# Which chunks GpSimd splits, and when VectorE prepares B, in a dense feed-forward stage

### What does this kernel compute?

```python
def swiglu(x, wg, wu, wd):
    return (jax.nn.silu(x @ wg) * (x @ wu)) @ wd
...
for layer in range(DEPTH):
    hn = rmsnorm(x, norm_mix[layer])
    z = hn @ w_in[layer]
    ya, hr, hi = s5_mixer(ua, ...)      # uses B, scaled by powers of the state matrix
    yb, vn = sgu_mixer(ub, vb, ...)
    x = x + concat(rmsnorm(ya), rmsnorm(yb)) @ w_out[layer]
    hn2 = rmsnorm(x, norm_ffn[layer])
    f = swiglu(hn2, ...) if layer % 2 == 0 else moe_swiglu(hn2, ...)
    x = x + f
```

### What does the change do?

GpSimd now subtracts two of every seven chunks, those in split buffers 3 and 5 (chunks 1, 6, 8, 13, 15, and so on to 64, 19 in all), where it had chunks 1 and 6 alone. The eight pieces of B stand after other chunks, all of them in the second half's gate, up and narrow chunks.

```diff
-POOL_LOWS = (1, 6)
+POOL_SLOTS = (3, 5)
 
 ANGLE_AT = (20, 24, 30)
 
-B_AT = (31, 33, 45, 66, 67, 68, 69, 70)
+B_AT = (41, 44, 45, 48, 49, 52, 53, 56)
 B_LOAD = 14
 ROT_AT = (33, 37, 42, 46, 51)
...
 def by_pool(n):
-    return n in POOL_LOWS
+    return (n + SHIFT) % NSPLIT in POOL_SLOTS
```

### Where does the old version spend its time?

The page is one execution under the profiler, slowest core; times in us unless marked ns, Lnnn a source line. Parts: engine busy times, 40 slices in busy tenths (PEclk is TensorE's granted clock), DMA queues, the critical chain, the costliest instruction groups (busy, mean ns, idle before and its releaser), DMA issues.

```text
span 844.3 us, 13782 instructions
## 1 busy us (share of the span) xinstructions
PE 812.2 (96%) x5080; PEld 631.9 (75%) x5080; DVE 556.5 (66%) x1023; ACT 400.9 (47%) x608; POOL 173.2 (21%) x165
## 2 busy tenths in 40 slices
PE   9999899999999999999999999998999998999994
PEld 7488679999999999758777887886866342865322
DVE  8999576567956666578762999699845131963115
ACT  7885454464334440486431686866642021750102
POOL 3811131000700001352211005324214000141003
PEclk9999999999999999999999899999999999999999
DMA  9603625646465421740500598987999999999992
GB/s 299 207 1 114 248 89 184 178 144 175 138 189 164 149 80 50 231 127 4 207 1 1 230 421 332 362 293 272 377 385 398 422 419 422 420 414 422 421 412 109
DMA packets 89474, 200.77 MB, mean 238 GB/s; under 512 B 26256, under 2 KB 48032, under 8 KB 89408
## 3 DMA queue, kind: packets, MB, share of 16 engines
q1 hardware_dynamic: 88480, 198.86, 64.4%
q10 hardware_dynamic: 576, 0.59, 0.2%
q0 software_dynamic: 352, 0.44, 0.2%
HBM read 198.25 MB, written 1.61 MB: 237 GB/s over the span
## 4 chain that ended last, share of the span: by engine, by line
PE 70%; DVE 9%; DMA 8%; SPq 5%; issue 3%; ACT 3%; POOL 1%; DVEq 0%; POOLq 0%; ACTq 0%
PE ps L1336 8%; PE ps L1335 8%; PE ps L1337 7%; PE ps L1539 6%; SPq L771 5%; DMA wraw_d<-in_moe_w_gate 4%; PE ps L1345 4%; PE ps L1429 4%; PE ps L1651 4%; PE ps L1652 4%; PE ps L1654 4%; PE ps L1667 3%; PE ps L1794 2%; PE ps L1795 2%; PE ps L1798 2%
## 5 line engine op out<-in xcount | busy, mean ns | idle before, releaser
L1335 PE MATMUL ps<-Md,split_u 128*128 128x288 f32 (+2 forms) x304 | 89.7, 295 | 0.2 <-DVE rs_sg L1851 0.2
L1337 PE MATMUL ps<-Md,split_u 128*128 128x288 f32 (+2 forms) x304 | 89.1, 293 | 0.0
L1851 DVE TENSOR_TENSOR xb<-xb,ps 128x288 f32<-128x288 f32 x80 | 33.3, 449 | 60.5 <-PE ps L1539 26.6
L1851 DVE TENSOR_TENSOR split_u<-raw,split_u 128x1024 fp32r<-128x1024 f32 (+2 forms) x37 | 45.7, 1249 | 21.7 <-ACT split_u L1006 21.6
L831 POOL TENSOR_TENSOR wrnd_g<-wraw_g,wrnd_g 128x1024 fp32r<-128x1024 f32 (+1 forms) x6 | 20.7, 3446 | 178.3 <-ACT wrnd_g L1012 178.3
L1851 DVE TENSOR_TENSOR wrnd_d<-wraw_d,wrnd_d 128x1376 fp32r<-128x1376 f32 (+2 forms) x20 | 34.1, 1728 | 35.0 <-ACT wrnd_d L1012 34.9
L1335 PEld LDWEIGHTS ps<-Md,split_u 128*128 128x128 f32 (+2 forms) x304 | 56.8, 187 | 0.4 <-issue 0.4
L1336 PE MATMUL ps<-hbr,split_u 128*128 128x288 f32 (+1 forms) x192 | 57.1, 297 | 0.0
L1337 PEld LDWEIGHTS ps<-Md,split_u 128*128 128x128 f32 (+2 forms) x304 | 56.9, 187 | 0.0
L1851 DVE TENSOR_TENSOR wrnd_g<-wraw_g,wrnd_g 128x1376 fp32r<-128x1376 f32 (+2 forms) x31 | 48.2, 1573 | 12.5 <-ACT wrnd_g L1012 12.2
L1851 DVE TENSOR_TENSOR wrnd_u<-wraw_u,wrnd_u 128x1376 fp32r<-128x1376 f32 (+2 forms) x34 | 56.3, 1684 | 0.0
(11 more groups left out here) (472 smaller groups left out, 2110.3 us busy)
## 6 DMA issues: line engine op xcount, KB each, us to landing
wraw_g<-in_moe_w_gate SPq DMA_DIRECT2D x31, 688.0 KB, 10.2
wraw_u<-in_moe_w_up SPq DMA_DIRECT2D x29, 688.0 KB, 16.9
wraw_d<-in_moe_w_gate SPq DMA_DIRECT2D x22, 688.0 KB, 10.0
wraw_g<-in_moe_w_down SPq DMA_DIRECT2D x28, 512.0 KB, 14.7
wraw_u<-in_moe_w_down SPq DMA_DIRECT2D x28, 512.0 KB, 12.9
raw<-in_ffn_w_gate SPq DMA_DIRECT2D x20, 512.0 KB, 4.2
raw<-in_ffn_w_up SPq DMA_DIRECT2D x20, 512.0 KB, 4.3
raw<-in_ffn_w_down SPq DMA_DIRECT2D x20, 512.0 KB, 4.2
```

What stands on the lines that cost most here:

```text
L1335: pe.matmul(out, w_hi, x_hi, start=start, stop=False)
L1337: return pe.matmul(out, w_lo, x_hi, start=False, stop=stop)
L1851: return dve.tensor_tensor(o, a, b, op)
```

### What were the times without the change?

| | |
|---|---|
| time, median of 3 runs (all) | 846.5 us (845.92 to 848.41) |
| profiled execution, its own time | 846.5 us |
| its span | 844.3 us |
| busy TensorE, matmuls | 812.2 us (96%) |
| busy VectorE | 556.5 us (66%) |
| busy ScalarE | 400.9 us (47%) |
| busy GpSimd | 173.2 us (21%) |

### Faster or slower?

Change in run time: +1.1%.

The kernel became slower: 855.15 us, median of 4 runs (853.4 to 857.51), against 846.21 us for the kernel before on the same chip. The ratio is 1.011, 95% interval 1.0086 to 1.0136. The forecast was 847.0 us, range 844.8 to 851.0.

What follows compares the result with a forecast made beforehand. The prediction took TensorE to bound the dense feed-forward stage, with at most 0.4 us to win and VectorE's added work fitting, so the stage's end would not move: no measurable change, 847.0 us, range 844.8 to 851.0.

Steps and rivals of the forecast that it cites:

- TensorE bounds the stage: Dense feed-forward stage: TensorE busy for 219.60 of 220.00 us, so taking work off VectorE wins 0.4 us at most.
- VectorE's work comes to 41.0 us in a stretch of 52 us: Second half's gate and up chunks: 31.42 + 15.75 for B pieces - 6.15 taken by GpSimd = 41.0 us, which fits.
- The buffers cover a lag of up to 19 us: Dense stage: buffers cover up to six chunks, some 19 us; only lag left when down chunks begin would show.
- The way to slower: Second half's 52 us: five collisions add 11 us, TensorE stands some 5 us, 851 us; slower by over 0.3%: chance 0.26.

### Why was the prediction wrong?

The main cause: the eight B pieces, moved among the gate and up chunks of the second half, filled VectorE there until the last full hidden product came late, and TensorE had nothing else to do. With the B pieces moved alone, GpSimd's share as before, the kernel took 853.15 us and the dense feed-forward stage was 6.35 us longer, of the 9.02 us of the whole change. With GpSimd's new share alone, the B pieces in their old places, the kernel took 845.18 us, no more than before.

- **TensorE bounds the stage, so at most 0.4 us can be won.** This held in the stage: with GpSimd's share alone it was 0.45 us shorter. The forecast named only one of the two waits of 0.2 us that make up the 0.4 us.
- **VectorE's work comes to 41.0 us in a stretch of 52 us, so it fits.** This step failed. The busy time of that stretch (240 to 292 us) came out near, at 41.89 us, but by luck: it holds the lengthening of operations that ran beside GpSimd's, and lacks work that slid out of the stretch, as the last B piece, which ran at 303 us, 11 us behind its end. (That piece follows chunk 56, a down chunk, and not one of gate, up and narrow.) With the B pieces moved alone the same sum, without GpSimd's share, gives 31.42 + 15.75 = 47.2 us, and 40.67 us were measured. And an engine that takes its work in order also spends time waiting in the middle of it. In each of four hidden products VectorE waits 1.70 us for ScalarE to round a chunk, when the subtraction is its own, and 0.75 us for the rounded product; 4 x 2.45 = 9.8 us were counted as room. In the kernel before, its waits outside the products came to 7.4 us from the first of these products to the last full one, and six more B pieces there need some 13.5 us. With the B pieces alone VectorE had, besides 0.19 us more inside each product, no other wait left, and the last full product came 5.2 us late. When half of the same pieces were put into the 1.70 us waits, the kernel took 846.36 us and TensorE's waits in the stage were back at the 0.4 us of the kernel before: that shows it was the waits.
- **The buffers cover a lag of up to 19 us, so most of a lag would be hidden.** This step failed as well. The seven buffers cover late subtractions: in the stage of the changed kernel TensorE waited for none. The last full hidden product has no such cover. Only two narrow chunks lie between the matmuls that feed it and the first down chunk, which sums into the part of `ps` that the product reads and so waits for it; in the kernel before the product had some 0.8 us to spare (6.11 us from its start to that of the down chunk, of which 5.28 are needed). Lateness beyond that was time in which TensorE stood: after the change the product was 8.8 us late, and TensorE stood for 7.1 us at it and for 0.9 us at an earlier product; with the last two B pieces taken out from ahead of it, it was 4.4 us late, and TensorE stood for 2.7 and 0.9 us.
- **The way to slower: collisions between VectorE and GpSimd fill the stretch, 851 us.** The forecast named the place where TensorE would stand, but took the smaller cause for the cause. With GpSimd's share alone a product's operation still took 2.44 us and not 0.76, and nothing was lost, since VectorE had the time to spare. On top of the B pieces, GpSimd's new share added 217.87 - 215.20 = 2.7 us to the stage: that is what the collisions cost beyond what the subtractions taken off VectorE gave back. It came from the rotations: GpSimd now took its subtractions in order between them, each waiting for its chunk, so the later steps ran beside the B pieces and no longer ahead of them. With the rotations moved back ahead of the B pieces, the changed kernel took 851.49 us, and its stage was that of the B pieces alone.
- **No term for the clock.** After the stall of 7.1 us matmuls started 0.24 us apart and not 0.13, TensorE's lower level of 1.2 GHz against 2.4, with a granted clock of 0.77 over 15 us. Some thirteen of them did, so 13 x 0.108 = 1.4 us more were lost; TensorE's busy time in the stage rose by as much, from 208.45 to 209.84 us for the same 1567 matmuls. With the stall of 7.1 us and the one of 0.9 us, less the 0.4 us of waits that the stage had before, that makes the 9.0 us.

The Trainium skill, page "SBUF — State Buffer", section "Who interferes with whom", states that VectorE and GpSimd share a pair of ports that acts as an exclusive lock, that a VectorE operation with two SBUF inputs contends with a GpSimd operation that reads SBUF, and that the order of issue decides which of the two blocks. The trace agrees: a VectorE operation of 0.76 us began at 297.58 us, 0.58 us into one of GpSimd's that ended at 299.42, and itself ended at 300.03 us.

### What carries over to other kernels?

Before work is moved into an engine's idle time, split that time: what is left at the end, waiting for the bottleneck, is room; a wait in the middle of an ordered sequence is not, unless the new work is put into that very wait. Then find the result whose place the bottleneck needs next, with little work between: lateness there is paid almost in full, while deep buffers elsewhere say nothing about it. And giving an engine new work with waits also delays what stands behind it in its order, which may then run beside something that it used to precede.

### What did the runs show of the hardware?

The clock fell only in the longer stalls: after TensorE stood for 4.24, 4.29 or 7.08 us the granted clock of the 15 us from 305 us on was 0.77, and after 2.68 us it was 1.00. Where GpSimd's subtraction had begun first, VectorE bore nearly all of the cost: with GpSimd's taking 2.41 and 2.42 us, VectorE's of 576 columns went from 0.76 to 2.44 and 2.45 us; with GpSimd's taking 2.76 us, one of 1024 columns went from 1.23 to 3.41 us.
